# Reordered first slots, a third convolution buffer, the product behind both chunks' taps, and the first LRU gates ahead of both halves of the gate matmuls

### What is the reference?

```python
u = rmsnorm(x, g)
xb, gate = jnp.split(u @ w_in, 2, axis=-1)
xc, new_buf = causal_conv(xb, conv_buf, conv_w, conv_b)      # 4 taps
# rg_lru on xc, in 8 blocks of 128 channels:
r  = sigmoid(einsum('btni,nij->btnj', xh, w_r) + b_r)
ig = sigmoid(einsum('btni,nij->btnj', xh, w_i) + b_i)
a = exp(-8 * r * softplus(-lam))
mult = sqrt(-expm1(2 * log_a))                               # 1 at position 0
h[t] = a[t] * h[t-1] + mult[t] * ig[t] * xc[t]
y = (h * silu(gate)) @ w_out
x = x + y
```

### Which lines change?

- Start: a small Exp on ScalarE ahead of everything; GpSimd scales blocks 2 and 3 (VectorE before); the reciprocal counts move ahead of the first transposes; block 5 squares into another scrap tile; on TensorE the transposes of block 4 go behind the first gates; on GpSimd the first cast goes ahead of block 4's scaling.
- A third XC, in the place of layer B's EXT; waits on its reuse move from slot t-1 to t-2.
- On VectorE `vmul` of the slot before goes behind both chunks' taps, and `keep_h` ahead of `ut`; the wait of ScalarE's tanh on `vmul` moves to the tanh that writes TI.
- On TensorE chunk 0's LRU gates go ahead of both chunks' gate columns (slots 1 to 15).
- Loads: W_out of A is issued one half each in slots 1 and 2 (both in slot 0 before), layer B's weights in slots 4 to 10 (2 to 5 before), the first residual rows three slots later.

```diff
         WK = sb("WK", [128, 8208], F32)
         XCB = sb("XCB", [128, 2, T], BF16)
-        EXT = [sb("EXT%d" % i, [128, 31 + T], F32) for i in range(2)]
+        EXTP = sb("EXTP", [128, 2, 31 + T], F32)
+        EXT = [EXTP[:, i, :] for i in range(2)]
...
+        XC, A2M, TR, SG, TI = [pair(0), pair(1), EXTP[:, :, 31:]], pair(3), [pair(4), pair(2)], [pair(5), pair(6)], pair(7)
         WIN = WK[:, 7168:7695]
...
-            if b < 4:
+            if b < 2:
                 e.wait_ge(dve_xs, b + 1)
+            elif b < 4:
+                e.wait_ge(pool_xs0, b - 1)
             else:
                 e.wait_ge(pool_xs, b - 3)
...
             for t in range(2 * NP):
                 inproj(t, 0, 0)
                 inproj(t, 1, 0)
-                if t == 0:
-                    transposes(4)
                 if t >= LAG and t != NP + 1:
                     out(t - LAG)
                 sample(t)
-                inproj(t, 0, 1)
-                if t < NP:
+                if t == 0:
+                    inproj(t, 0, 1)
                     lru_gates(t, 0)
+                    transposes(4)
                     inproj(t, 1, 1)
                     lru_gates(t, 1)
-                else:
+                elif t < NP:
+                    lru_gates(t, 0)
+                    inproj(t, 0, 1)
+                    inproj(t, 1, 1)
+                    lru_gates(t, 1)
+                else:
+                    inproj(t, 0, 1)
                     inproj(t, 1, 1)
                     if t == NP + 1:
...
-                junk = XS0[b] if b < 4 else XS[:, :]
+                junk = XS0[b] if b < 4 else XS0[2] if b == 5 else XS[:, :]
                 if b < 4:
...
                     e.wait_ge(pe_tr, 4)
-                if t >= 2 and ci == 0:
-                    e.wait_ge(pool_hg, t - 1)
-                    e.wait_ge(dve_hst, t - 1)
-                e.activation(out=XC[t % 2][:, ci, :], in_=PA[:, ci, :], func=AF.Identity, scale=vcol(c, V_CW0 + 3),
+                if t >= 3 and ci == 0:
+                    e.wait_ge(pool_hg, t - 2)
+                    e.wait_ge(dve_hst, t - 2)
+                e.activation(out=XC[t % 3][:, ci, :], in_=PA[:, ci, :], func=AF.Identity, scale=vcol(c, V_CW0 + 3),
                              bias=vcol(c, V_CB)).then_inc(act_xc, 1)
 
...
             def tanhs(t, ci):
                 n, c = 2 * t + ci, 2 * (t % 4) + ci
                 e.wait_ge(pe_ri, n + 1)
-                if t and ci == 0:
-                    e.wait_ge(dve_v, t)
                 if t >= 2 and ci == 0:
                     e.wait_ge(dve_scan, 2 * t - 2)
                 e.activation(out=TR[t % 2][:, ci, :], in_=PR[:, 0, :], func=AF.Tanh, scale=0.5, bias=HBR[:, c:c + 1]).then_inc(act_th, 1)
+                if t and ci == 0:
+                    e.wait_ge(dve_v, t)
                 e.activation(out=TI[:, ci, :], in_=PR[:, 1, :], func=AF.Tanh, scale=0.5, bias=HBI[:, c:c + 1]).then_inc(act_th, 1)
 
...
                     e.wait_ge(pool_ho, n - 1)
+                else:
+                    e.wait_ge(pool_hg, NP - 1)
+                    e.wait_ge(dve_hst, NP - 1)
                 e.activation(out=EXT[ci][:, 31:31 + T], in_=PA[:, ci, :], func=AF.Copy).then_inc(act_ext, 1)
 
...
-                    for b in blocks(t)[:1]:
-                        square(b)
-                        rstd(b)
+                    if t:
+                        for b in blocks(t):
+                            square(b)
+                            rstd(b)
                     conv_tap(t, 1)
                     if t:
                         multiplier(t - 1)
                     else:
+                        for b in blocks(t):
+                            square(b)
+                            rstd(b)
                         e.wait_ge(dve_der, 6)
-                        square(5)
-                        rstd(5)
                     tanhs(t, 0)
                     silu(t)
...
                         e.wait_ge(dve_conv, 4 * n + 2 - k)
-                    xc = XC[t % 2][:, ci, d:T]
+                    xc = XC[t % 3][:, ci, d:T]
                     e.scalar_tensor_tensor(out=xc, in0=PA[:, ci, 0:T - d], scalar=vcol(c, V_CW0 + k), in1=xc,
                                            op0=ALU.mult, op1=ALU.add).then_inc(dve_conv, 1)
                 if t >= 4:
                     e.wait_ge(pool_hc, 5 * (t - 4) + 5)
                 e.tensor_copy(out=H0p[:, c, :], in_=PA[:, ci, T - 3:T]).then_inc(dve_h0, 1)
                 e.wait_ge(dve_conv, 4 * n + 3)
-                xc = XC[t % 2][:, ci, 0:3]
...
+            e.wait_ge(pool_init, 2)
+            for g, w in enumerate(POOL_W):
+                e.tensor_copy(out=RC[:, g, :], in_=IOTI).then_inc(dve_rc, 1)
+                e.wait_ge(dve_rc, 3 * g + 1)
+                e.tensor_scalar(out=RC[:, g, :], in0=RC[:, g, :], scalar1=float(w), scalar2=None, op0=ALU.min).then_inc(dve_rc, 1)
+                e.wait_ge(dve_rc, 3 * g + 2)
+                e.reciprocal(out=RC[:, g, :], in_=RC[:, g, :]).then_inc(dve_rc, 1)
             e.wait_ge(pe_vec, 1)
             e.tensor_copy(out=VT[:], in_=PA[:, 0, 0:128].rearrange("p (c r) -> p c r", r=16)[:, :, 0:12]).then_inc(dve_vt, 1)
             scale_first(0)
             e.wait_ge(dve_vt, 1)
-            ut(0)
-            for b in range(1, 4):
-                scale_first(b)
-                if b > 1:
-                    ut(b - 1)
-            ut(3)
+            scale_first(1)
+            for b in range(4):
+                ut(b)
             e.tensor_scalar(out=K1, in0=lamv, scalar1=-1.0, scalar2=0.0, op0=ALU.mult, op1=ALU.max).then_inc(dve_der, 1)
             e.tensor_scalar(out=HBR, in0=VT[:, :, V_BR], scalar1=0.5, scalar2=None, op0=ALU.mult).then_inc(dve_der, 1)
...
             e.tensor_tensor(out=K1, in0=K1, in1=SCR, op=ALU.add).then_inc(dve_der, 1)
             e.wait_ge(dve_der, 5)
             e.tensor_scalar(out=K1, in0=K1, scalar1=-4.0, scalar2=None, op0=ALU.mult).then_inc(dve_der, 1)
...
+                    if t == 0:
+                        ut(4)
                 if 0 < t <= NP:
                     vmul(t - 1)
-                if t < NP:
-                    conv(t, 0)
-                    if t == 0:
-                        ut(4)
-                    conv(t, 1)
-                else:
+                if t >= NP:
                     pooled(t, 0)
                     pooled(t, 1)
...
                     bterm(t - 1)
                     scan(t - 1)
+                    keep_h(t - 1)
                 for b in blocks(t)[-1:]:
                     ut(b)
-                if 0 < t <= NP:
-                    keep_h(t - 1)
                 sample_last(t)
             gate_z(2 * NP - 1)
...
             e.wait_ge(pool_init, 2)
+            for b in range(2, 4):
+                e.wait_ge(act_rs, 2 * b + 2)
+                e.tensor_scalar(out=XS0[b], in0=XN0[b][:, :], scalar1=SS[:, b:b + 1], scalar2=0.0,
+                                op0=ALU.mult, op1=ALU.add).then_inc(pool_xs0, 1)
             first_weights(0)
             first_weights(1)
...
                     a_squared(t - 1)
                 if t == 0:
+                    cast(t, 0)
                     scale(4)
-                    cast(t, 0)
                     cast(t, 1)
                     scale(5)
...
                 if t - LAG > NP:
                     final_rstd(t - LAG - 1)
                 sample(t)
-                if t == 0:
-                    w_out_dma(0, 0)
-                    w_out_dma(0, 1)
-                elif t == 2:
-                    w_in_dma(1, 0, 0)
-                    w_in_dma(1, 0, 1)
-                elif t == 3:
-                    w_in_dma(1, 1, 0)
-                    w_in_dma(1, 1, 1)
-                elif t == 4:
+                if t in (1, 2):
+                    w_out_dma(0, t - 1)
+                elif 4 <= t < 8:
+                    w_in_dma(1, (t - 4) // 2, t % 2)
+                elif t == 8:
                     e.dma_start(out=W_grp[:], in_=b_w_grp.rearrange("g (kc p) j -> p (g kc) j", p=128)).then_inc(ld_wgrp, 16)
-                elif t == 5:
-                    w_out_dma(1, 0)
-                    w_out_dma(1, 1)
+                elif t in (9, 10):
+                    w_out_dma(1, t - 9)
             final_rstd(2 * NP - LAG - 1)
             sample(2 * NP)
...
             def load_xr(o):
                 if o < 2:
-                    e.wait_ge(dve_xs, 3 + o)
+                    e.wait_ge(pool_xs0, 1 + o)
...
                 if t == 8:
                     e.dma_start(out=FN[:], in_=fnorm.partition_broadcast(128)).then_inc(ld_fn, 16)
-                if t < 4:
-                    load_xr(t)
+                if 3 <= t < 7:
+                    load_xr(t - 3)
```

More of the change, by code:

```diff
@@ L102, in build_program @@
         NEGH = sb("NEGH", [128, 1], F32)
+        SETC = sb("SETC", [128, 1], F32)
         ST = sb("ST", [128, NCH, 19], F32)
@@ L115, in pair @@
             return WK[:, 1024 * i:1024 * i + 1024].rearrange("p (c t) -> p c t", t=T)
```

(42 more changed lines are left out.)

### What does the profiler show before the change?

The page is one execution under the profiler, slowest core; times in us unless marked ns, Lnnn a source line. Parts: engine busy times, 40 slices in busy tenths (PEclk is TensorE's granted clock), DMA queues, the critical chain, the costliest instruction groups (busy, mean ns, idle before and its releaser), DMA issues.

```text
span 492.7 us, 8334 instructions; the slowest of 8 cores (490.6 to 492.7 us)
## 1 busy us (share of the span) xinstructions
PE 417.0 (85%) x2312; PEld 195.3 (40%) x2312; DVE 396.2 (80%) x501; ACT 308.4 (63%) x452; POOL 249.3 (51%) x305
## 2 busy tenths in 40 slices
PE   1647588698897988878997989989999999999993
PEld 1313233243333433333443446435444446444441
DVE  1877969999999999999979776886877676687685
ACT  4469789999888888989876423424754542433242
POOL 0446887868767776456555422334432652232141
PEclk9998888899999999999998999999999999999998
DMA  7999999997784444323445463551324322362165
GB/s 223 285 173 226 185 210 177 178 185 107 159 224 128 129 129 119 100 86 82 130 128 150 83 196 95 160 153 36 115 82 129 108 86 86 80 186 101 43 204 209
DMA packets 30868, 69.77 MB, mean 142 GB/s; under 512 B 2435, under 2 KB 15747, under 8 KB 30806
## 3 DMA queue, kind: packets, MB, share of 16 engines
q1 hardware_dynamic: 19312, 57.09, 39.0%
q0 software_dynamic: 11472, 12.06, 17.9%
q10 hardware_dynamic: 38, 0.08, 0.1%
HBM read 63.64 MB, written 18.36 MB: 166 GB/s over the span
## 4 chain that ended last, share of the span: by engine, by line
PE 44%; DVE 18%; issue 11%; DMA 10%; ACT 8%; POOL 6%; SPq 1%; DVEq 0%; POOLq 0%; ACTq 0%
PE PO L479 13%; PE PA L311 10%; PE PG L311 8%; DMA W_in<-a_w_in 7%; DVE WK L746 4%; DMA HG<-a_w_in 3%; ACT L562 3%; PE PR L337 3%; DVE WK L772 3%; POOL HG L1096 2%; DVE ST L779 2%; PE PO L286 2%; DVE HG L832 2%; DVE XR L785 2%; ACT WK L563 2%
## 5 line engine op out<-in xcount | busy, mean ns | idle before, releaser
L311 PE MATMUL PG<-UT,W_in 128*128 128x512 bf16 x512 | 122.7, 389 | 5.3 <-DMA W_in<-a_w_in 5.3
L311 PE MATMUL PA<-UT,W_in 128*128 128x512 bf16 x512 | 120.7, 390 | 1.6 <-DVE UT L730 1.6
L479 PE MATMUL PO<-W_out,HG 128*128 128x512 bf16 x464 | 104.9, 379 | 4.6 <-POOL HG L1096 3.9
L746 DVE SCALAR_TENSOR_TENSOR WK<-PA,VT,WK 128x511 f32<-128x511 f32 (+2 forms) x96 | 71.6, 746 | 10.9 <-ACT WK L544 3.9
L311 PEld LDWEIGHTS PG<-UT,W_in 128*128 128x128 bf16 x512 | 50.5, 100 | 67.8 <-issue 13.5
L553 ACT ACTIVATE WK<-PG 128x1024 f32<-128x1024 f32 x32 | 32.8, 1024 | 65.9 <-PE PG L311 65.8
L311 PEld LDWEIGHTS PA<-UT,W_in 128*128 128x128 bf16 x512 | 50.2, 100 | 59.3 <-issue 8.3
L479 PEld LDWEIGHTS PO<-W_out,HG 128*128 128x128 bf16 x464 | 44.7, 98 | 61.4 <-issue 8.7
L1128 POOL COPY ST<-EXT 128x15 f32<-128x15 f32 x32 | 11.8, 371 | 100.3 <-ACT EXT L584 100.3
L730 DVE TENSOR_TENSOR UT<-PO,VT 128x1024 bf16<-128x1024 bf16 x30 | 36.3, 1211 | 24.4 <-PE PO L286 24.4
L1096 POOL TENSOR_TENSOR HG<-WK 128x1024 bf16<-128x1024 f32 x16 | 37.7, 2354 | 30.8 <-DVE WK L772 30.8
(11 more groups left out here) (177 smaller groups left out, 644.6 us busy)
## 6 DMA issues: line engine op xcount, KB each, us to landing
XN<-x_p SPq DMA_DIRECT2D x32, 512.0 KB, 5.6
XR<-x_p SPq DMA_DIRECT2D x32, 512.0 KB, 6.3
x_p<-XR SPq DMA_DIRECT2D x16, 512.0 KB, 3.9
y_p<-XR SPq DMA_DIRECT2D x14, 512.0 KB, 2.7
W_in<-b_w_in POOLq DMA_DIRECT2D x4, 1024.0 KB, 17.1
W_in<-a_w_in POOLq DMA_DIRECT2D x2, 1024.0 KB, 27.8
W_out<-a_w_out POOLq DMA_DIRECT2D x2, 1024.0 KB, 32.1
W_out<-b_w_out POOLq DMA_DIRECT2D x2, 1024.0 KB, 14.4
```

The lines of the kernel that those rows point to most:

```text
L311: last = e.matmul((PG if half else PA)[:, ci, :], lhsT=W_in[l][:, k, m * 128:(m + 1) * 128], rhs=ut[:, k, :], start=(k == 0), stop=(k == N ...
L479: last = e.matmul(bank[:, half, :], lhsT=hg[:, k, s * 128:(s + 1) * 128], rhs=W_out[l][:, k, half * 512:(half + 1) * 512], start=(k == 0), ...
L746: e.scalar_tensor_tensor(out=xc, in0=PA[:, ci, 0:T - d], scalar=vcol(c, V_CW0 + k), in1=xc, op0=ALU.mult, op1=ALU.add).then_inc(dve_conv, 1)
```

### How long did it take before?

| | |
|---|---|
| median of the runs | 494.31 us (lowest 493.76) |
| the profiled execution | 494.33 us, its span 492.7 us (slowest core) |
| busy, share of the span | PE 85%, DVE 80%, ACT 63%, POOL 51% |
| DVE in 40 slices, tenths | `1877969999999999999979776886877676687685` |
| PE in 40 slices, tenths | `1647588698897988878997989989999999999993` |
| granted PE clock, tenths | `9998888899999999999998999999999999999998` |
| mean share of the DMA engines | `7999999997784444323445463551324322362165` |
| W_out of layer A, issue to landing | 32.1 us (2 of 1024 KB) |
| second columns of layer A's W_in | 27.8 us (2 of 1024 KB) |

### What was predicted before the run?

VectorE was taken to set layer A's slots, ScalarE close behind; 10 us off the slots and 4 us off the start took 494.3 to 480 us, range 472 to 488.

### What happened to the run time?

Slower: a run takes 1.3% more time than it did.

The kernel after takes 500.29 us (499.73 to 500.75), the one before 494.19 us on the same chip: a ratio of 1.0126, with a 95% interval of 1.0106 to 1.0146. It is slower by 6.1 us; 480 had been forecast.

A forecast was written before the change was run, and what follows sets the result against it.

The forecast's parts named there:

- 10 us off VectorE's slots: Layer A: the shorter copy and ScalarE's ended wait were to save 0.75 us in each of about 13 slots.
- 4 us off the start: Start: TensorE's 5.27 us wait for input weights was to shrink and slot 0's gates come earlier, partly hidden behind VectorE.
- its case for a slower kernel: Layer A: first gates hold TensorE for GpSimd's square and cast, some 3 us a slot; about 503 us; over 2% slower 0.05.
- TensorE's clock to be full: Layer A's slots: TensorE, busy 41.77 of 50 us, was taken to run at its full clock.
- The copy of the last h: VectorE in layer A: put straight behind the scan, the copy was to take up to 1.47 us less per slot.
- The prediction's slot of 13.4 us: Layer A: scan to scan 13.4 us instead of 14.15, set by ScalarE's 12.5 us plus waits and VectorE's 12.7 plus waits.
- The 12.7 us that the prediction gave VectorE: Layer A: VectorE's part of a slot, 14.15 - 1.47 us, to which the prediction still added its waits.
- The wait for the kept state (0.48 us): Layer A: ScalarE's 0.48 us wait for the copy of the last h, to be removed by the third convolution buffer.

### Why was the prediction wrong: four slots without an output projection, and TensorE's clock?

**The main cause of the slower time is the place of the first LRU gates.** These two matmuls need chunk 0's convolution, which GpSimd casts for them; the change puts them ahead of all 16 gate-column matmuls of the slot. With that order alone put back, the kernel takes 489.36 us instead of 500.29, and with that order alone brought into the kernel before, 504.96 instead of 494.67. Put back in slots 1 to 4 only, it gives 491.65. So the order costs 10 to 11 us, some 8.6 of them in four slots, and the rest of the change is worth some 5 us (489.36 against 494.67).

**How it costs that.** In slots 1 to 4 no output projection stands between the branch columns and the gates. The LRU gates wait 5.3 to 5.4 us for GpSimd's cast, with nothing else on TensorE; in the old order half the gate columns fill part of that wait. Over the 16 gate-column matmuls behind it the granted clock is 0.59 to 0.77, and they take 4.7 to 6.1 us instead of 3.6. ScalarE's silu waits for them (3.38 us in one slot), and ScalarE's next tap, and with it the next cast, come that much later. With the gate columns computed a second time in the wait, the order unchanged, the kernel took 494.3 us: about 6 of the 10.9 us came back with the clock. In slots 3 and 4, where the clock was then 1.00 and the doubled matmuls waited for no weights, it was 4.2 of 5.0 us (28.4 us, against 32.6 in the kernel after and 27.6 with the order put back). So in the early slots the clock is most of the loss; the order's own share over the whole kernel was not split off.

The Trainium skill, "TensorE: Matmul & The Clock Gate", section "What's actually happening", says that the array runs at 1.2 or 2.4 GHz according to how busy it has been. The traces agree: in the kernel after, 16 gate-column matmuls took 3.62 us in slot 5, at a granted clock of 1.00, and 5.72 us in slot 2, behind the wait of 5.33 us, at 0.63.

**The step that failed.** The sum of the prediction, 10 us off VectorE's slots and 4 us off the start, held nothing for the gates' new place. The prediction named this mechanism, the gates holding TensorE for the cast, as its case for a slower kernel, but took it for unlikely (0.05 for over 2% slower) and put it at some 3 us in each of 15 slots, on TensorE's work in a window at 200 to 250 us, where 3.6 us of output projection stand ahead of the gates. (It counted 32 gate-column matmuls behind them; there are 16.) It held TensorE's clock to be full, from the same window. In slots 1 to 4 neither holds. It took rows from these slots for the weights and the copy, but did not price the gates there, although the trace of before shows slow matmuls behind waits for the same cast (3.11 us here, 3.49 us one slot later) and a granted clock of 0.84 to 0.86:

```profile
...
75.86 0.59 PE L323 MATMUL PR<-XCB,W_r 128*128 128x512 bf16 x1 [3.11 <-POOL XCB L1068]
...
76.67 2.85 PE L311 MATMUL PG<-UT,W_in 128*128 128x512 bf16 x8
...
```

```profile
...
60.00:75.00 15.00, 12.29 (x51) 4.98 (x49) 10.36 (x17) 11.05 (x17) 10.70 (x12) 0.84 1.04 200
75.00:100.00 25.00, 19.54 (x87) 8.20 (x88) 23.57 (x30) 22.95 (x30) 21.93 (x23) 0.86 1.11 177
...
```

In place of 3 us in every slot, the first gates of the kernel after wait 5.3 to 5.4 us in slots 1 to 4, and at most 1.93 us in the slots behind. That the 503 us of its slower case lie near the measured 500.29 is chance: they come from fifteen slots at 0.6 us each, the measured loss from four at 1.6 us on average.

**VectorE's time came, the slot's did not.** The copy of the last h was to lose up to 1.47 us of stall per slot, and it did: 0.16 us instead of 1.62, and VectorE busy 42.20 of 50 us instead of 47.13. From this the prediction took 0.75 us off each of 13 slots. Slots 5 to 10 take 14.1 to 14.3 us, as before (14.1 to 14.4). ScalarE, busy 43.77 of the 50 us from 200 to 250 us, nearly fills them. The prediction's slot of 13.4 us left it 0.9 us of short waits over 12.5 us of work; its two waits below are 1.04 and 0.56 us. (The 12.7 us that the prediction gave VectorE was the whole slot less 1.47, so it still held VectorE's waits; 42.20/50 of 14.2 are 12.0 us of work.) The timeline of after, one such slot:

```profile
...
157.50 0.16 DVE L797 TENSOR_TENSOR ST<-WK 128x2 f32<-128x2 f32 x1
...
157.60 2.35 POOL L1110 TENSOR_TENSOR HG<-WK 128x1024 bf16<-128x1024 f32 x1 [2.51 <-DVE WK L790]
...
159.90 0.96 POOL L1229 DMA_DIRECT2D W_grp<-b_w_grp  x1
...
160.88 1.91 POOL L1075 TENSOR_TENSOR WK<-WK 128x1024 f32<-128x1024 f32 x1
...
162.88 1.06 ACT L585 ACTIVATE WK<-WK 128x1024 f32<-128x1024 f32 x1 [1.04 <-POOL WK L1075]
...
168.23 1.03 ACT L564 ACTIVATE WK<-PG 128x1024 f32<-128x1024 f32 x1 [0.56 <-PE PG L317]
...
```

Behind VectorE's scan GpSimd does the gate product (2.35 us), the transfer's issue (0.96) and the square (1.91), one after the other; ScalarE waits 1.04 us for the square, and later 0.56 us for the gate columns. The wait for the kept state (0.48 us) went, and these took its place. Whether GpSimd's row is the limit was tried, with the gate order put back and the issue moved ahead of the product: slots of 13.3 to 13.4 us appeared, but every fourth grew to 16.6 to 17.2, with TensorE waiting for the gate product (2.12 us in one) and then taking 5.25 us for 16 matmuls, and the kernel took 493.81 us, as much as before. The kernel after itself speaks for the issue as one limit: once the last weight transfer is issued, in slot 10, slots 11, 12 and 14 take 13.75 to 13.80 us, on every core. So a slot of 13.4 us, the size predicted, is possible and was not held; what holds it at 14.2 us as a whole stays open.

**The start was about right.** The prediction counted 4 us for the weights' earlier arrival and the earlier first gates. TensorE's wait of 5.27 us for weights is gone, and with the gate order put back the fifth scan starts at 103.49 us instead of 107.31: 3.8 us, of which 3.3 lie in slots 1 to 4. How much of this is the weights and how much VectorE's shorter work was not split. In the kernel after, the new order uses it up.

### What carries over to other kernels?

Moving an instruction ahead in an in-order queue is safe only in those iterations in which its input is ready by then: look at the first iterations of a software pipeline, where the work that fills the wait does not exist yet. A wait of an engine that is not the bottleneck can still cost twice, once as idle time and once in the slower clock after it; read the granted clock of the very stretch. And time taken from the busiest engine is gained only if the next engine's waits end earlier too: follow what each of them waits for through one whole slot.

### What did the runs show of the hardware, unexpected?

- Filling a wait with useless work paid: 64 matmuls more in slots 1 to 4 took the kernel from 500.29 to 494.3 us.
- A wait's length did not tell by itself whether the clock would drop: in the kernel before, 8 gate-column matmuls took 2.85 us after a wait of 3.11 us; with the order put back in the kernel after, 1.89 us after a wait of 3.21 us. Nor did it for shorter waits: in the kernel after, 16 matmuls of the output projection took 3.61 us after a wait of 2.21 us and 5.30 us after one of 2.00 us.
- VectorE and GpSimd held each other up, but only for some instructions. The copy of two columns fell from 1.62 to 0.16 us once GpSimd's product no longer ran beside it; GpSimd's cast of the second chunk, which now runs beside VectorE's product of two arrays, rose from 0.61 to 1.45 us, while the first chunk's cast, beside the taps that read PSUM, stayed at 0.61. The Trainium skill, "SBUF — State Buffer", section "SBUF: two separate sides", says that VectorE instructions with two SBUF inputs and GpSimd instructions that read SBUF lock each other out of a shared port pair; these rows agree with it.
